# Token-major keys and values of a chunked scan by full transposes, and the inverse's first blocks turned by VectorE

## The diff under test

B, K and V are kept chunk-major (chunk, head pair, token), so a chunk of one tensor is one contiguous stretch of 512 elements. `tokens` is now four 128x128 transposes into one PSUM bank, each of two head pairs at once. In the transposed tile the two pairs lie in the two halves of the partitions, and ScalarE takes the tile out by four copies of 64 partitions, two of which cross to the other half. The first blocks are turned by VectorE's own transpose from SBUF to SBUF, without TensorE and PSUM. The PSUM tiles that follow move by one bank.

```diff
-            def tokens(name, src, c):
-                halves(f"tok{name}{c}", lambda p, b_, q: both(o(b_, q), at_(src, p, c * C), eye2))
...
-            def diagonal(c):
-                halves(f"D{c}", lambda p, b_, q: both(o(b_, q), at_(DT_[c % 2], p), eye2),
-                       lambda hf: pe.wait_ge(S("DT_ready"), c + 1))
+            def tokens(name, src, c):
+
+                t = first[f"tok{name}{c}"]
+                begin(t)
+                x = src.rearrange("p m c -> p (m c)")
+                for j in range(4):
+                    mm = pe.transpose(ps[:, t % 8, j * P:(j + 1) * P], x[:, j * P:(j + 1) * P], ident)
+                end(mm)
...
+            def copy_tokens(name, dst):
+
+                t = first[name]
+                filled(t)
+                for i, rows_ in enumerate(halves_of):
+                    x = ps[rows_, t % 8, :].rearrange("p (q e c) -> p q e c", q=4, e=2)
+                    for e, to in enumerate(halves_of):
+                        ins = act.activation(dst[to, i:HP:2, :], x[:, :, e, :], ACT.Copy)
+                ins.then_inc(act_freed, 1)
...
-                    copy_halves(f"tokB{n}", B_tok[n % 2])
-                    copy_halves(f"tokK{n}", K_tok[n % 2])
+                    copy_tokens(f"tokB{n}", B_tok[n % 2])
+                    copy_tokens(f"tokK{n}", K_tok[n % 2])
...
+            def diagonal(c):
+
+                dve.wait_ge(S("DT_ready"), c + 1)
+                dve.transpose(D_.rearrange("p m c -> p (m c)"), DT_[c % 2].rearrange("p m c -> p (m c)")
+                              ).then_inc(S("D_ready"), 1)
...
-                    copied(f"D{n}", D_)
+                    diagonal(n)
```

More of the change, by code:

```diff
@@ L91, in plan_tiles @@
     for x in "BKV":
-        add(f"tok{x}0", 2, "a")
+        add(f"tok{x}0", 1, "a")
     add("g2", DT, "a")
-    add("D0", 2)
     inverse(0)
@@ L105, in plan_tiles @@
             add(f"KG{n}", 2)
-            add(f"tokV{n}", 2, "a")
+            add(f"tokV{n}", 1, "a")
             add(f"S{c}", 2)
@@ L110, in plan_tiles @@
             if n < CHUNKS - 1:
-                add(f"tokB{n}", 2, "a")
-                add(f"tokK{n}", 2, "a")
-            add(f"D{n}", 2)
+                add(f"tokB{n}", 1, "a")
+                add(f"tokK{n}", 1, "a")
             add(f"state_in{c}", 2)
@@ L442, in build, with chunks @@
         xs_hi = {"k": AR_(8), "r": AR_(5), "v": AR_(8)}
-        Af, Bf, bonus, Rf, Kf, Vf, gf, Ef = A_(0), A_(2), A_(1), A_(3), A_(4), A_(5), A_(8), A_(10)
+        Af, bonus, Rf, gf, Ef = A_(0), A_(1), A_(3), A_(8), A_(10)
+        by_chunk = [arena[:, n * TW:(n + 1) * TW].rearrange("p (c m t) -> p c m t", c=CHUNKS, m=DT) for n in (2, 4, 5)]
+        Bc, Kc, Vc = ([x[:, c] for c in range(CHUNKS)] for x in by_chunk)
+        Bm, Km, Vm = ([x[:, :, m, :] for m in range(DT)] for x in by_chunk)
+        def chunks(x):
+            return x.rearrange("p (c t) -> p c t", c=CHUNKS)
         kT, k_raw = feat(arena[:, o_kT:o_kT + TW]), A_(2)
@@ L494, in build @@
                 n_join += 1
-        PAGE_BANKS, SCORES, FOX, OUT = (7, 0, 1, 2), 3, 5, 6
+        q_bank = first["q"] % 8
+        PAGE_BANKS = [(q_bank + n) % 8 for n in (5, 6, 7, 0)]
+        SCORES, FOX, OUT = q_bank + 1, (q_bank + 3) % 8, (q_bank + 4) % 8
+        assert SCORES < 7
         TURNED, OWN = slice(256, 384), slice(384, 384 + TS)
@@ L974, in body @@
                     at = p * T + c * C
-                    return both(o_wide(b_, q), at_(src, p, c * C), lambda pr: own[pr, :, at:at + C])
+                    return both(o_wide(b_, q), at_(src, p), lambda pr: own[pr, :, at:at + C])
                 halves(f"{name}{c}", body, lambda hf: pe.wait_ge(S("scan_in"), c + 1))
             def tokens(name, src, c):
-                halves(f"tok{name}{c}", lambda p, b_, q: both(o(b_, q), at_(src, p, c * C), eye2))
-            def tokens_of(name, src, c):
-                halves(f"tok{name}{c}", lambda p, b_, q: both(o(b_, q), at_(src, p), eye2))
-            def diagonal(c):
-                halves(f"D{c}", lambda p, b_, q: both(o(b_, q), at_(DT_[c % 2], p), eye2),
-                       lambda hf: pe.wait_ge(S("DT_ready"), c + 1))
+                t = first[f"tok{name}{c}"]
[4 more added lines that the diff above has]
+                end(mm)
             def centred(c):
@@ L1023, in inverse @@
                 for n_lv, lv in enumerate(lvs):
-                    prev = f"D{c}" if lv == lvs[0] else f"DD{c}_{lvs[n_lv - 1]}"
                     join = join_[join_count[c, lv] % 2]
@@ L1027, in inverse @@
                            lambda hf: pe.wait_ge(S("join_ready"), join_count[c, lv] + 1),
-                           lambda hf: dve_done(first[prev] + hf))
+                           lambda hf: dve_done(first[f"DD{c}_{lvs[n_lv - 1]}"] + hf) if n_lv else
+                           pe.wait_ge(S("D_ready"), c + 1))
                     if lv != lvs[0]:
@@ L1039, in inverse @@
                         spread(c - 1)
-            grams("BG", Bf, 0)
-            grams("KG", Kf, 0)
-            for name, src in (("B", Bf), ("K", Kf), ("V", Vf)):
+            grams("BG", Bc[0], 0)
+            grams("KG", Kc[0], 0)
+            for name, src in (("B", Bc), ("K", Kc), ("V", Vc)):
                 if name == "V":
                     dve_done(tl("v", DT - 1))
-                tokens(name, src, 0)
+                tokens(name, src[0], 0)
             act_done(first["g1"])
@@ L1051, in _ @@
                 end(pe.matmul(bank(t, T), g2[:, m * P:(m + 1) * P], root[:, :], start=True, stop=True))
-            diagonal(0)
             inverse(0)
@@ L1078, in _ @@
                 halves(f"X{c}", solve_rhs,
-                       lambda hf: act_done(first[f"tokV{c}"] + hf),
+                       lambda hf: act_done(first[f"tokV{c}"]),
                        lambda hf: dve_done(first[f"KG{c}"] + hf),
@@ L1083, in _ @@
                 if not sample:
-                    grams("BG", Bf, n)
+                    grams("BG", Bc[n], n)
                 halves(f"U{c}", lambda p, b_, q: both(o(b_, q), at_(DT_[two], p), at_(X_, p)),
@@ L1088, in _ @@
                 if not sample:
-                    grams("KG", Kf, n)
-                    tokens("V", Vf, n)
+                    grams("KG", Kc[n], n)
+                    tokens("V", Vc[n], n)
                     def states(p, b_, q):
@@ L1094, in states @@
                         return both(o(b_, q), at_(K_tok[two], p), at_(V_tok[two], p), False, True)
-                    halves(f"S{c}", states, lambda hf: act_done(first[f"tokK{c}"] + hf),
+                    halves(f"S{c}", states, lambda hf: act_done(first[f"tokK{c}"]),
                            lambda hf: act_done(first[f"U{c}"] + hf))
@@ L1105, in _ @@
                     if n < CHUNKS - 1:
-                        tokens("B", Bf, n)
-                        tokens("K", Kf, n)
-                    diagonal(n)
+                        tokens("B", Bc[n], n)
+                        tokens("K", Kc[n], n)
                     states_in(c)
@@ L1115, in _ @@
                         pe.wait_ge(S("last_ready"), 2)
-                        tokens_of("B", B_last, n)
-                        tokens_of("K", K_last, n)
+                        tokens("B", B_last, n)
+                        tokens("K", K_last, n)
                     inverse(n)
@@ L1517, in _ @@
                 act.wait_ge(dve_freed, freed["d"][tl("k", m) + 1])
-                act.activation(A_(10)[:, m, :], Kf[:, m, :], ACT.Square, scale=prm("rw_k_k", m)
+                act.activation(chunks(A_(10)[:, m, :]), Km[m], ACT.Square, scale=prm("rw_k_k", m)
                                ).then_inc(S("kk_sq"), 1)
@@ L1538, in _ @@
             for m in range(DT):
-                act.activation(A_(2)[:, m, :], A_(7)[:, m, :], ACT.Identity, scale=prm("rw_k_a", m),
+                act.activation(Bm[m], chunks(A_(7)[:, m, :]), ACT.Identity, scale=prm("rw_k_a", m),
                                bias=omka[:, m:m + 1]).then_inc(S("k_scale"), 1)
@@ L1586, in inverse @@
                         deviation(c - 1)
-            copy_halves("tokB0", B_tok[0])
-            copy_halves("tokK0", K_tok[0])
-            copy_halves("tokV0", V_tok[0])
+            copy_tokens("tokB0", B_tok[0])
+            copy_tokens("tokK0", K_tok[0])
+            copy_tokens("tokV0", V_tok[0])
             for m in range(DT):
@@ L1601, in _ @@
                 if n < CHUNKS:
-                    copy_halves(f"tokV{n}", V_tok[n % 2])
+                    copy_tokens(f"tokV{n}", V_tok[n % 2])
                     copy_halves(f"Y{c}", chunk(Yf, c))
@@ L1951, in k_out @@
                     filled(tl("k", m))
-                    free(CP(Kf[:, m, :], bank(tl("k", m), T)))
+                    free(CP(Km[m], chunks(bank(tl("k", m), T))))
             def head_rn(name, root_, rn):
@@ L2033, in v_out @@
                     filled(tl("v", m))
-                    free(CP(Vf[:, m, :], bank(tl("v", m), T)))
+                    free(CP(Vm[m], chunks(bank(tl("v", m), T))))
```

(18 more changed lines are left out.)

## What the kernel has to compute

```python
def step(S, inp):
    r_t, w_t, k_t, v_t, kk_t, a_t = inp
    sa = jnp.einsum('bhij,bhj->bhi', S, kk_t)
    S = (S * w_t[:, :, None, :]
         - sa[..., None] * (kk_t * a_t)[:, :, None, :]
         + v_t[..., None] * k_t[:, :, None, :])
    y = jnp.einsum('bhij,bhj->bhi', S, r_t)
    return S, y
```

## Where the time went without the edit

| what | value |
|---|---|
| median of three runs | 1664.65 us (1664.02 to 1665.62) |
| profiled execution, its own time | 1663.21 us |
| span of its profile | 1661.6 us |
| TensorE matmul busy | 1603.3 us (96%) |
| VectorE busy | 977.0 us (59%) |
| ScalarE busy | 659.2 us (40%) |

### Profiler output for the unedited kernel

The page is one execution under the profiler, slowest core; times in us unless marked ns, Lnnn a source line. Parts: engine busy times, 40 slices in busy tenths (PEclk is TensorE's granted clock), DMA queues, the critical chain, the costliest instruction groups (busy, mean ns, idle before and its releaser), DMA issues.

```text
span 1661.6 us, 36549 instructions
## 1 busy us (share of the span) xinstructions
PE 1603.3 (96%) x15294; PEld 1503.9 (91%) x15294; DVE 977.0 (59%) x1553; ACT 659.2 (40%) x966; POOL 90.2 (5%) x132
## 2 busy tenths in 40 slices
PE   5999999999999999999999999999899988999997
PEld 4999997998988899999988999999777768999996
DVE  5655546685667466554458555544777666655532
ACT  4433334562333454333333433433355444433320
POOL 0000000002222100000000440000000000000000
PEclk9999999999999899999999999999999998999998
DMA  6444453430010354444443554446689993444441
GB/s 200 148 145 147 150 150 97 145 110 16 16 29 10 101 181 149 144 147 149 146 152 102 179 152 151 145 156 213 221 293 375 378 335 117 150 145 147 140 159 51
DMA packets 206829, 255.12 MB, mean 154 GB/s; under 512 B 17898, under 2 KB 188058, under 8 KB 206570
## 3 DMA queue, kind: packets, MB, share of 16 engines
q1 hardware_dynamic: 202682, 246.33, 44.7%
q0 software_dynamic: 4016, 6.88, 1.6%
HBM read 246.83 MB, written 6.35 MB: 152 GB/s over the span
## 4 chain that ended last, share of the span: by engine, by line
PE 87%; DVE 9%; ACT 1%; DMA 1%; issue 1%; SPq 0%; POOL 0%; DVEq 0%; POOLq 0%
PE ps L705 22%; PE ps L707 22%; PE ps L706 22%; PE ps L957 8%; PE ps L952 4%; PE ps L1221 3%; PE ps L1309 2%; DVE ring_r L1777 2%; DVE arena L1931 1%; DMA arena<-in_x_sample 1%; DVE arena L2452 1%; PE ps L1304 1%; DVE arena_r L1777 1%; PE ps L1138 1%; PE ps L1237 1%
## 5 line engine op out<-in xcount | busy, mean ns | idle before, releaser
L705 PE MATMUL ps<-arena_r,ring_r 128*128 128x320 f32 x2032 | 634.5, 312 | 6.1 <-DVE xn_r L1792 3.1
L707 PE MATMUL ps<-arena_r,ring_r 128*128 128x320 f32 x2032 | 631.2, 311 | 0.0
L1777 DVE TENSOR_TENSOR ring_r<-ring,ring_r 128x2048 fp32r<-128x2048 f32 (+1 forms) x130 | 291.3, 2241 | 245.0 <-ACT ring_r L1399 142.3
L705 PEld LDWEIGHTS ps<-arena_r,ring_r 128*128 128x128 f32 x2032 | 384.8, 189 | 9.9 <-DVE ring_r L1777 3.9
L707 PEld LDWEIGHTS ps<-arena_r,ring_r 128*128 128x128 f32 x2032 | 384.4, 189 | 0.0
L706 PE MATMUL ps<-arena_r,ring_r 128*128 128x320 f32 x1136 | 351.7, 310 | 0.0
L706 PE MATMUL ps<-xn_r,ring_r 128*128 128x320 f32 x896 | 279.6, 312 | 0.0
L706 PEld LDWEIGHTS ps<-arena_r,ring_r 128*128 128x128 f32 x1136 | 213.9, 188 | 0.2
L1777 DVE TENSOR_TENSOR arena_r<-arena,arena_r (+3 forms) x155 | 141.9, 923 | 106.4 <-ACT arena_r L1399 45.1
L705 PE MATMUL ps<-arena_r 128*128 128x320 f32 x592 | 183.2, 309 | 0.0
L707 PE MATMUL ps<-arena_r 128*128 128x320 f32 x592 | 182.9, 309 | 0.0
(11 more groups left out here) (339 smaller groups left out, 1939.0 us busy)
## 6 DMA issues: line engine op xcount, KB each, us to landing
ring<-in_ffn_w_in SPq DMA_DIRECT2D x67, 1024.0 KB, 5.1
arena<-in_cache_v SPq DMA_DIRECT2D x64, 512.0 KB, 6.7
ring<-in_cache_k SPq DMA_DIRECT2D x64, 512.0 KB, 5.6
ring<-in_ffn_w_out SPq DMA_DIRECT2D x24, 1024.0 KB, 5.2
arena<-in_ffn_w_in SPq DMA_DIRECT2D x21, 1024.0 KB, 5.1
ring<-in_rw_w_rkv SPq DMA_DIRECT2D x11, 1024.0 KB, 5.1
ring<-in_ffn_w_out SPq DMA_DIRECT2D x12, 768.0 KB, 4.7
arena<-in_ffn_w_out SPq DMA_DIRECT2D x8, 1024.0 KB, 5.2
```

Of the source, the lines that this page charges most:

```text
L705: pe.matmul(out, part(s, 1)[:, k, cs], x_hi, start=first_, stop=False)
L707: return pe.matmul(out, part(s, 0)[:, k, cs], x_hi, start=False, stop=last)
L1777: return TT(out, x, high.bitcast(F32), ALU.subtract)
```

## Measured

About level: a run takes 0.35% less time than it did.

The changed kernel takes 1658.02 us (median of 7 runs, 1656.16 to 1661.46), the kernel before 1664.26 us in the same comparison: a ratio of 0.9965 with a 95% interval of 0.9953 to 0.9977, so 6.2 us faster. The profiled execution took 1659.17 us, with a span of 1657.5 us.

The account below looks back on a forecast made before the run. TensorE was taken to bound the scan: 7.5 us from token turns and 5.3 from first blocks leave it, 12.8 in all, but ScalarE's doubled copies let about 5 arrive. Forecast 1659.5 us, range 1654 to 1664.

Parts of the forecast that it names:

- The bound: Scan: TensorE bounds it, busy 30.90 of 32.00 us at full granted clock in the stretch holding most of the second chunk.
- Five turns: First blocks of the inverse: turns of about 1.05 us net leave TensorE, 5.3 us saved in all.
- VectorE's transpose: Turn of the first blocks: replaces VectorE's own copies, should fit in TensorE's work on the incoming states; no cost given.
- The loss to ScalarE: Token copies ahead of Z: they double, so of 12.8 us saved on TensorE only about 5 us reaches the end.
- the opening and the first two chunks: Start of the scan: opening gains about 1 us, first chunk about 1.7, middle chunks about 0.5 there and 0.5 from V.
- The price of a copy: ScalarE's token copies: 0.445 us each, 3.56 us ahead of Z, then 1.2 centred, 0.63 wo and 0.4 for Z.
- The last chunk: End of the scan: gains little, as its B and K copies stand straight ahead of Z.
- The slower case: Five chunks: doubled copies hold up Z by 2 us more in each than counted, 5 us loss, 1670 us; chance 0.08.

## Looking back

### Why the prediction was right, and where it missed

**The main cause.** The change made the kernel 6.2 us faster (ratio 0.9965, 0.9953 to 0.9977), because it takes work out of the queue of TensorE, which bounds the scan (busy 189.33 of its 194.80 us before); most of what arrives comes from the smaller half of that work. With the turn of the first blocks on VectorE alone the kernel took 1658.95 us against 1663.64 us, 4.7 us faster; with the transposes of B, K and V alone it took 1662.42 us, a difference that can't be told from none (ratio 0.9984 to 1.0005). At an equal clock the transposes save an estimated 2.9 us: the mean granted clock of that kernel's executions was lower, 0.9822 against 0.9837. They take more than that out of TensorE's queue, but each of them needs four ScalarE copies of 64 partitions in place of two of 128, at 377 ns against 380 ns each, and these copies stand in front of ScalarE's copy of Z, for which TensorE waits. That wait rose from 0.4 to 5.3 us. With two copies of 128 partitions put back, and everything else of the change kept (so that the head pairs stay on the wrong partitions and the values are not the reference's), it fell to 0.7 us and the kernel took 1653.96 us.

The halves do not simply add. With the transposes alone TensorE waits for ScalarE's Z in the last chunk only, 2.84 us. With the turn of the first blocks on VectorE as well, waits of 1.25 us in the opening and of 0.61 and 0.63 us in two middle chunks come on top. With the turn still on TensorE, its work hid these copies.

**The bound: right.** It was said that TensorE's order of work bounds the scan and that what leaves its queue counts. Five turns of about 1.05 us each were to bring 5.3 us; alone they brought 4.7 us. VectorE's transpose was given no cost because it replaces VectorE's own copies and fits beside TensorE's work on the incoming states. It takes 0.706 us for 128x512 fp32 elements, less than the two copies that it replaces (0.42 us each), and TensorE's waits for VectorE's copies in the inversion stayed at 1.4 us against 1.2. The Trainium skill says under "VectorE: DVE Perf Modes", in "The three transpose paths", that this engine turns blocks of 32x32 and no larger matrix. The first blocks here are 2x2 blocks on the diagonal, which lie inside such blocks; no run here tries a larger one.

**The loss to ScalarE: right in kind, and in its total partly by luck.** The prediction took 12.8 us out of TensorE and let about 5 arrive, because of the doubled copies. The scan became 5.5 us shorter. With single copies it took 183.60 us, 11.2 us under the kernel before, and the low clock near the end cost both the same 5.1 us, so most of the 12.8 us was to be had. The total fits better than its parts: the opening and the first two chunks gained 5.6 us where 3.7 were said, and the last chunk and what follows it lost 1.1 us where a little gain or nothing was said.

**The price of a copy: too high.** Eight copies in a row were put at 3.56 us, 0.445 each, read from a stretch in which the tiles were still arriving. They took 3.11 us, a pace of 0.39 us. The copies behind them were added up by their durations, 1.2 us for the centred output and 0.63 for `wo`, although they overlap: they follow each other after 0.97 and 0.52 us. From the end of the output product Y to the first DD of the inversion, in the second chunk, 5.85 us passed (449.31 to 455.16) where 7.25 had passed before (454.48 to 461.73), a gain of 1.4 us where about 0.5 was forecast. The first two chunks gained 2.0 and 2.3 us where 1.7 and 1.0 were said; 0.7 us of the second is a stall in the kernel before that the trace names no cause for. The third gained the 1.0 us that was said, and that is luck: from Y to DD it gained 1.5 us (5.86 against 7.33), and from its start to Y it lost 0.5 us, for which no cause is shown. The Trainium skill says under "ScalarE: Activation LUTs", in "What ACT_TABLE_LOAD costs", that an ACTIVATE with immediate scale and bias takes 186 ns and 0.833 ns for each element; for the 256 elements of one partition this gives an estimate of 399 ns. These copies have no bias operand, and the 377 ns for 64 partitions and 380 ns for 128 are close to it.

**The last chunk: missed.** It was to gain "little". Its stretch became 0.32 us longer. By the prediction's own prices about 2.6 us leave TensorE's queue there (three token turns and one turn of first blocks), but the wait for Z rose from 0.43 to 2.84 us, since the copies of B and K can start only when VectorE has scaled the last inputs and ScalarE then does all eight nearly directly ahead of Z; a wait of 0.36 us for that scaling is new as well. Splitting the copies in the kernel before made the wait 2.06 us at the same place. The prediction saw that these copies stand straight ahead of Z but counted no wait that would outweigh the work saved.

**Behind the last chunk's first DD: not in the count.** This part became 0.75 us longer. In the profiles compared, the low granted clock near the end of the scan cost an estimated 6.8 us in the kernel after and 5.1 before; the prediction has no term for the clock.

**The slower case: not reached.** The doubled copies would have had to hold up Z by 2 us more in each of the five chunks than was counted. They held it by 1.25 us in the opening, nothing in the first chunk, 0.6 in two and 2.84 in the last, 5.3 us in all.

### What to carry to other kernels

A transpose that packs two tiles into one is paid for where the tile is taken out: when the packing puts the parts on the wrong partitions, count the copies, since a copy of half the partitions costs as much as one of all. Work moved off the bounding engine is worth most where the engine that takes it over does no more than before, as in the turn of the first blocks. A chain of short copies on an engine that is 40% busy still sets the pace where it stands ahead of the one copy that the bounding engine waits for. And where the gain is a few microseconds, compare the granted clock of the executions before a difference, or its absence, is put down to the edit.

### What the runs showed of the hardware that was not expected

Two copies of 128 partitions from one PSUM bank follow each other faster than those of 64: four took 1.21 us (0.30 us each) where eight of 64 took 3.11 (0.39 each), with nearly the same mean time of one (386 and 377 ns). In the kernel before, split copies that cross no partitions also took 1.56 us for four. Why the copies of 64 partitions overlap less is not shown.

TensorE's granted clock falls to half (1.2 of 2.4 GHz) near the end of the scan in the profile of every kernel that ran here, in a part that is densely busy with small matmuls; how much is lost differs between the profiles. Windows of the changed kernel:

```profile
core 0: us, PE busy (x) PEld busy (x) DVE busy (x) ACT busy (x) POOL busy (x), PEclk, DMA share, GB/s
522.95:526.95 4.00, 1.50 (x50) 1.53 (x52) 0.70 (x2) 2.55 (x7) 2.32 (x4) 0.99 0.02 4
526.95:530.95 4.00, 3.96 (x85) 3.53 (x81) 1.52 (x4) 1.15 (x4) 0.00 (x0) 0.58 0.02 4
530.95:534.95 4.00, 3.93 (x124) 3.83 (x126) 2.43 (x7) 1.72 (x1) 0.00 (x0) 1.00 0.01 4
534.95:538.95 4.00, 4.00 (x114) 4.00 (x113) 0.76 (x2) 0.00 (x0) 0.00 (x0) 0.77 0.01 4
538.95:542.95 4.00, 4.00 (x79) 4.00 (x79) 0.79 (x3) 0.00 (x0) 0.00 (x0) 0.50 0.00 0
```

and of the kernel with the token transposes alone:

```profile
524.56:528.56 4.00, 1.16 (x41) 1.05 (x37) 0.00 (x0) 3.44 (x9) 1.63 (x3) 1.00 0.13 30
528.56:532.56 4.00, 3.89 (x132) 3.62 (x127) 2.40 (x6) 1.70 (x4) 0.69 (x2) 1.00 0.02 4
532.56:536.56 4.00, 4.00 (x135) 3.87 (x131) 2.21 (x7) 1.18 (x1) 0.00 (x0) 1.00 0.01 4
536.56:540.56 4.00, 4.00 (x86) 4.00 (x84) 0.76 (x2) 0.00 (x0) 0.00 (x0) 0.53 0.02 4
```

In the first the clock falls right behind the wait for Z (0.58) and again later; in the second, with an equally long wait, it stays at 1.00 there and falls only later. So the low clock behind the wait can't be put down to the wait, although it is absent with single copies, as was expected. What both share is the later fall, which the kernel before has as well. The table gives the share of full speed that is missing in windows of 4 us over the end of the scan, added up, for the one profile of each kernel, and the mean granted clock over all its executions. The scan without the missing clock and the span times the clock are estimates of the time at full clock, as far as TensorE sets the time.

| kernel | scan, us | clock missing, us | scan without it | executions | mean clock | span times clock, us |
|---|---|---|---|---|---|---|
| before | 194.80 | 5.12 | 189.7 | 29 | 0.9837 | 1634.5 |
| changed | 189.28 | 6.84 | 182.4 | 7 | 0.9827 | 1628.2 |
| changed, with single copies | 183.60 | 5.12 | 178.5 | 6 | 0.9833 | 1624.0 |
| turn of the blocks alone | 191.18 | 6.84 | 184.3 | 12 | 0.9830 | 1629.7 |
| transposes alone | 190.94 | 5.12 | 185.8 | 12 | 0.9822 | 1631.6 |
| before, copies split | 196.95 | 6.84 | 190.1 | 12 | 0.9817 | 1635.0 |

Within each kernel the executions with the lower mean clock are the longer ones (correlation of -0.70 to -0.93). The differences in the last column have standard errors of 0.6 to 0.8 us. By both estimates the transposes alone save 3 to 4 us and the split copies cost about 0.5 us, where the timed medians show 1.2 us saved and 3.3 us lost. By the scans the two halves save 3.9 and 5.3 us, but together 7.2. Whether the kernels with more copies bring the lower mean clock about is not shown by any run here.
